# Interleaving the first two quarters, copying row terms within DRAM, and early homes for the output projection's tiles

### Which function is being tuned?

```python
proj = x @ w_in                                  # (8, 2048, 2048) @ (2048, 10280)
q, k, v, f_logit, z_att, z_ssd, xbc, dt_raw = split(proj)
# attention group: 8 heads x 128
F = cumsum(log_sigmoid(f_logit + b_forget), axis=1)
att = softmax(causal(q @ k.T * scale + F[t] - F[s])) @ v * silu(z_att)
# state-space group: 32 heads x 64, 8 groups of B and C with state 128
xs, B, C = split(silu(causal_depthwise_conv(xbc, conv_w, conv_b)))     # 4 taps
dt = softplus(dt_raw + dt_bias)
h_t = exp(dt_t * A) * h_{t-1} + dt_t * B_t x_t^T                       # in chunks of 128
y = C_t h_t + d_skip * xs
y = group_rmsnorm(y * silu(z_ssd)) * ssd_norm_w
out = layer_norm(alpha * x + concat(att, y) @ w_out)                   # w_out: (3072, 2048)
```

### What was edited?

The list scheduler gets a larger margin for TensorE's dependencies, other modelled durations, and two DMA streams. The input loads come in the order of `stream`; steps 0 and 1 are projected together (`first`), x of quarters 2 and 3 is loaded behind results of them, and later steps have another order of units. The row terms `arowd` are stored once and copied 15 times from DRAM to DRAM. The ring `xsf` has four buffers instead of two. Output weights go to fixed homes in order of release; the first mixture tile lies where the prologue's tiles were, x tiles 0 and 1 where quarter 3 of x was, and the residual is added in place, with four x tiles. `after` adds dependencies on buffers without taking them over. The last tile is normalised in quarters, with the scaling on ScalarE.

```diff
-        self.margin = {"pe": 0.45, "act": 0.05, "dve": 0.05, "pool": 0.05, "sp": 0.1}
+        self.margin = {"pe": 1.0, "act": 0.05, "dve": 0.05, "pool": 0.05, "sp": 0.1}
...
+        for b in after:
             if b.w is not None:
                 deps.add(b.w)
             deps.update(b.r)
...
-    XSF = ring(2, [128, 512], BF16, "xsf")
+    XSF = ring(NXSF, [128, 512], BF16, "xsf")
...
+    stream = ["fdt", (0, 0), (0, 1), "k", (0, 2), (0, 3), "xs0", "q", "xs1", (1, 0), (1, 1), (1, 2), (1, 3), "B", "C",
+              "tok0", "tok1", "tok2", "tok3"]
...
-        for c in range(4):
-            pairs.append((arowd[:, 4 * q + c, :, :].rearrange("k p l -> p k l"),
-                          cs[32:64, c * 128:(c + 1) * 128].unsqueeze(1).to_broadcast([32, 16, 128])))
-        DMA("sp", pairs, "row%d" % q, [bc], [b_row[q]], pr, 1310720, 150.0)
+        DMA("sp", [(arowd[0, 4 * q:4 * q + 4, :, :].rearrange("c p l -> p c l"),
+                    cs[32:64, :].rearrange("p (c l) -> p c l", c=4))], "row%d" % q, [bc], [b_row[q]], pr, 65536, 30.0)
+        pairs.append((arowd[1:16, 4 * q:4 * q + 4, :, :].rearrange("k c p l -> k (c p l)"),
+                      arowd[0:1, 4 * q:4 * q + 4, :, :].rearrange("k c p l -> k (c p l)").to_broadcast([15, 16384])))
+        DMA("sp", pairs, "rows%d" % q, [bc], [b_row[q]], pr, 1310720, 100.0)
...
+    first = [("fdt", 0), ("k", 0), ("xs0", 0), ("q", 0), ("xs1", 0), ("k", 1), ("xs0", 1), ("q", 1), ("fdt", 1),
+             ("xs1", 1), ("B", 0), ("B", 1), ("C", 0), ("C", 1)]
+    first += [("tok%d" % tt, q) for q in (0, 1) for tt in range(4)]
+    for n, (kind, q) in enumerate(first):
+        do_unit(kind, q, 0, q, due())
+    for j in range(4):
+        x_load(2, j, 60 + j, [BTr[0][1] if j < 2 else CTr[0][1]])
     for s in range(32):
         i, q = s // 4, s % 4
-        if q == 0 and i > 0:
-            pass
-        project(s, i, q)
-        if q == 3 and i < 7:
-            for k, nm in enumerate(names_of(i + 1)):
-                slab_load(nm, s * STEP + k * STEP / 10.0)
+        start[s] = T[0] - (4 * UNIT if s == 0 else 0)
+        if s >= 2:
+            kinds = ["k", "xs0", "q", "xs1", "tok0", "B", "tok1", "C", "tok2", "tok3"]
+            if i == 0:
+                kinds = ["fdt"] + kinds
+            elif q == 0:
+                kinds = ["k", "xs0", "q", "xs1", "B", "C", "tok0", "tok1", "tok2", "tok3"]
+            for kind in kinds:
+                t = due()
+                do_unit(kind, s, i, q, t)
+                if s == 2 and kind in ("k", "xs0", "q", "xs1"):
+                    x_load(3, ("k", "xs0", "q", "xs1").index(kind), t, [KT[2][1]])
+                if q == 3 and i < 7 and kind in FM:
+                    slab_load((kind, i + 1), t + 3)
+            T[0] += 4.5
+            if q == 3 and i < 7:
+                for j in range(4):
+                    slab_load(("tok%d" % j, i + 1), T[0])
...
+    homes = []
+    for k in range(2):
+        homes.append((extra[k], b_extra[k], pro_bufs, start[20]))
     for q in range(3):
         for j in range(4):
-            wb.append(at(xoff + (q * 4 + j) * 4096, [128, 2048], BF16, "wo"))
-            b_wb.append((b_xq[q][j], 28 * STEP + q * STEP + 42 + j * 8))
-    for k in range(NSLOT):
-        s = (slot_i[0] + k) % NSLOT
-        wb.append(slots[s])
-        b_wb.append((b_slot[s], 31 * STEP + k * 4 + 2))
-    for k in range(2):
-        wb.append(extra[k])
-        b_wb.append((b_extra[k], 28 * STEP))
-    order = [22, 23] + list(range(0, 22))
-    for kb in range(24):
-        w = order[kb]
-        DMA("pool", [(wb[w][:, :], wv[kb])], "wo%d" % w, [], [b_wb[w][0]] + (pro_bufs if w >= 22 else []), b_wb[w][1],
-            1 << 20)
-
-    mtr = [(at(coff + k * 6144, [128, 24, 128], BF16, "mT"), Buf("mT%d" % k)) for k in range(2)]
-    assert coff + 2 * 6144 <= cend
+            homes.append((at(xoff + (q * 4 + j) * 4096, [128, 2048], BF16, "wo"), b_xq[q][j], [], start[28 + q] + j))
+    for n, k in enumerate(("k", "xs0", "q", "xs1", "B", "C", "tok0", "tok1", "tok2", "tok3")):
+        homes.append((slots[SLOT_OF[k]], b_slot[SLOT_OF[k]], [], base - 60 + n))
+    wb = [h[0] for h in homes]
+    b_wb = [h[1] for h in homes]
+    for kb, (ap, buf, also, pr) in enumerate(homes):
+        DMA("pool", [(ap[:, :], wv[kb])], "wo%d" % kb, [], [buf], pr, 1 << 20, after=also)
...
+    mtr = [(at(poff + 2 * 4096, [128, 24, 128], BF16, "mT"), Buf("mT0")), (at(coff, [128, 24, 128], BF16, "mT"), Buf("mT1"))]
+    mtr.append((at(coff + 6144, [128, 24, 128], BF16, "mT"), Buf("mT2")))
...
+    xt = [(at(xoff + (12 + 2 * k) * 4096, [128, D], F32, "xt"), Buf("xt%d" % k)) for k in range(2)]
+    xt += [(at(o + k * 8192, [128, D], F32, "xt"), Buf("xt%d" % (2 + k))) for k in range(2)]
...
-        first = []
-        if t < 2:
-            first = conv_bufs
-        elif t == 2:
-            first = late_bufs
+        first = [pro_bufs, conv_bufs, conv_bufs][t] if t < 3 else []
...
+        first = [b_xq[3][0:2], b_xq[3][2:4], late_bufs, late_bufs][t] if t < 4 else []
...
+        grp = [(4 * j, 4 * j + 4) for j in range(6)]
+        if t == 0:
+            grp = [(4 * j, 4 * j + 4) for j in range(3)] + [(12, 14)] + [(j, j + 1) for j in range(14, 24)]
...
+            STT(r[:, ns], r[:, ns], ALPHA, banks[bk][:, :], ALU.mult, ALU.add, 512, [bkb[bk]], [br], tb + n * 5.2)
...
+            STT(mv[:, k, 3:4], mv[:, k, 0:1], -1.0, mv[:, k, 2:3], ALU.mult, ALU.mult, 1, [], [b_mv[k]], tb + 22)
+            bq = [Buf("rq%d" % j) for j in range(4)]
+            for j in range(4):
+                js = slice(j * 512, (j + 1) * 512)
+                rj = r[:, js]
+                ACT(rj, rj, AF.Identity, 512, [br, b_mv[k]], [bq[j]], tb + 22, bias=mv[:, k, 3:4],
+                    scale=mv[:, k, 2:3], nptr=2)
+                TT("dve", rj, rj, lng[:, js], ALU.mult, 512, [b_ln], [bq[j]], tb + 22)
+                TT("pool" if j == 1 else "dve", rj, rj, lnb[:, js], ALU.add, 512, [b_ln], [bq[j]], tb + 22 + 0.1 * j)
+                DMA("sp", [(out[t * 128:(t + 1) * 128, js], rj)], "outq%d" % j, [bq[j]], [], tb + 23, 1 << 18)
```

More of the change, by code:

```diff
@@ L93, in __init__, with op @@
         self.lastkey = {}
-        self.margin = {"pe": 0.45, "act": 0.05, "dve": 0.05, "pool": 0.05, "sp": 0.1}
-    def op(self, eng, fns, dur, reads=(), writes=(), prio=0.0, tail=0.06, key=None, nbytes=0, rate=300.0):
+        self.margin = {"pe": 1.0, "act": 0.05, "dve": 0.05, "pool": 0.05, "sp": 0.1}
+    def op(self, eng, fns, dur, reads=(), writes=(), prio=0.0, tail=0.06, key=None, nbytes=0, rate=300.0,
+           after=()):
         o = Op(len(self.ops), eng, fns, dur, tail, prio, key, nbytes, rate)
@@ L106, in op @@
         for b in writes:
+            if b.w is not None:
+                deps.add(b.w)
+            deps.update(b.r)
+        for b in after:
             if b.w is not None:
@@ L135, in schedule @@
         avail = {e: [] for e in ENGS}
-        dma_free = 0.0
+        dma_free = {"pool": 0.0, "sp": 0.0}
         def release(i):
@@ L183, in schedule @@
             if o.key is not None:
-                st = max(s + o.dur, dma_free)
-                dma_free = st + o.bytes / (o.rate * 1000.0)
-                o.fin = dma_free + 1.8
+                st = max(s + o.dur, dma_free[o.eng])
+                us = o.bytes / (o.rate * 1000.0)
+                if o.eng == "sp" and dma_free["pool"] > st:
+                    us += min(2.5 * us, dma_free["pool"] - st)
+                dma_free[o.eng] = st + us
+                o.fin = dma_free[o.eng] + 1.6
             else:
@@ L259, in emit @@
         self.nsems = len(sem_order)
+        self.sem_order = sem_order
         from contextlib import ExitStack
@@ L333, in make_wpack @@
     return wp
-CP_FIELDS = [("ident", 128), ("e127", 128), ("prm", 8), ("dskip", 32), ("convw", 128), ("convb", 32),
+CP_FIELDS = [("prm", 8), ("dskip", 32), ("convw", 128), ("convb", 32), ("ident", 128), ("e127", 128),
              ("rst", 512), ("normw", 2048), ("lng", 2048), ("lnb", 2048)]
@@ L383 @@
 NSLOT = 10
+NXSF = 4
 def build_program():
@@ L431, in build_program @@
     conv_bufs = [b for _, b in U + ACC]
-    cst = alloc([128, 456], F32, "cst")
+    cst = alloc([128, 200], F32, "cst")
     b_cst = Buf("cst")
@@ L483, in build_program @@
     b_tab = [Buf("tab%d" % q) for q in range(4)]
+    st6 = alloc([128, 2, 24], F32, "st6")
+    mv = alloc([128, 2, 4], F32, "mv")
     poff = cur[0]
@@ L487, in build_program @@
     rst = alloc([64, 512], F32, "rst")
+    idn = alloc([128, 256], F32, "idn")
+    b_idn = Buf("idn")
     b_rst = Buf("rst")
@@ L500, in build_program @@
     late_bufs += b_tab
-    pro_bufs = b_pt + [b_tokt, b_tmp2, b_rst, b_fdt]
+    pro_bufs = b_pt + [b_tokt, b_tmp2, b_rst, b_fdt, b_idn]
     assert cur[0] - poff >= 3 * 4096
@@ L530, in ACT @@
             kw["accum_out"] = accum
-        dur = 0.13 + 0.093 * nptr + n * 0.000833 + (0.19 if accum is not None else 0)
```

(159 more changed lines are left out.)

### What did one profiled run look like?

The page is one execution under the profiler, slowest core; times in us unless marked ns, Lnnn a source line. Parts: engine busy times, 40 slices in busy tenths (PEclk is TensorE's granted clock), DMA queues, the critical chain, the costliest instruction groups (busy, mean ns, idle before and its releaser), DMA issues.

```text
span 1813.0 us, 31889 instructions; the slowest of 8 cores (1774.5 to 1813.0 us)
## 1 busy us (share of the span) xinstructions
PE 1667.4 (92%) x9048; PEld 799.4 (44%) x9048; DVE 1153.1 (64%) x2338; ACT 858.0 (47%) x1958; POOL 887.0 (49%) x1380
## 2 busy tenths in 40 slices
PE   5879899999999999999999999999999549999996
PEld 2334445444444444444444444444444214444442
DVE  3357668768767877677777777776775224444544
ACT  2346666666566556656666665566665200000000
POOL 3045557666655665555556556555665303222221
PEclk9979999999999999999999999999999769999998
DMA  9973772274137215521642272255449845444431
GB/s 157 162 134 80 117 141 73 59 128 101 46 65 143 63 52 96 113 58 53 112 112 56 54 147 68 49 93 119 103 100 145 115 133 134 145 128 142 154 111 70
DMA packets 193262, 187.26 MB, mean 103 GB/s; under 512 B 126336, under 2 KB 152064, under 8 KB 188864
## 3 DMA queue, kind: packets, MB, share of 16 engines
q1 hardware_dynamic: 175664, 122.04, 26.4%
q0 software_dynamic: 17424, 63.18, 21.5%
HBM read 188.58 MB, written 34.60 MB: 123 GB/s over the span
## 4 chain that ended last, share of the span: by engine, by line
PE 58%; issue 12%; DVE 11%; DMA 5%; SPq 5%; POOL 5%; ACT 4%; DVEq 0%; POOLq 0%; another core or an unknown queue 0%; ACTq 0%
PE bank L521 58%; DVE acc L554 6%; SPq L578 3%; POOL t L543 2%; SPq L580 2%; DMA xq<-xT 1%; DMA xtok<-xsf 1%; ACT u L532 1%; POOL ss L543 1%; DMA mixd<-yn 1%; DVE xsf L554 1%; ACT acc L532 1%; DVE yn L554 1%; DVE BT L554 1%; DVE CT L554 1%
## 5 line engine op out<-in xcount | busy, mean ns | idle before, releaser
L521 PE MATMUL bank<-xq,slab 128*128 128x512 bf16 x3072 | 700.3, 380 | 2.1 <-ACT acc L532 1.8
L521 PE MATMUL bank<-slab,xq 128*128 128x512 bf16 x2048 | 501.0, 384 | 8.4 <-ACT acc L532 4.8
L521 PEld LDWEIGHTS bank<-xq,slab 128*128 128x128 bf16 x3072 | 296.4, 98 | 338.6 <-issue 18.2
L554 DVE SCALAR_TENSOR_TENSOR acc<-u,cw,acc 128x512 f32<-128x512 f32 x384 | 337.6, 892 | 16.0 <-ACT acc L532 6.7
L521 PEld LDWEIGHTS bank<-slab,xq 128*128 128x128 bf16 x2048 | 197.1, 99 | 209.5 <-issue 20.9
L532 ACT ACTIVATE dec<-rowb,nb 128x128 bf16<-128x128 f32 x512 | 202.9, 400 | 45.3 <-PE bank L521 27.1
L521 PE MATMUL bank<-wo,mT 128*128 128x512 bf16 x768 | 181.8, 386 | 0.0
L543 POOL TENSOR_TENSOR xdd<-xtok,dtde 128x256 bf16<-128x256 bf16 x120 | 83.4, 696 | 174.0 <-PE bank L521 101.2
L532 ACT ACTIVATE P<-bank,boff 128x512 bf16<-128x512 f32 x192 | 132.0, 688 | 72.5 <-PE bank L521 69.8
L521 PE MATMUL bank<-slab,mT 128*128 128x512 bf16 x640 | 149.0, 379 | 0.2 <-issue 0.2
L554 DVE SCALAR_TENSOR_TENSOR rr<-xt,bank 128x512 f32<-128x512 f32 x64 | 43.9, 686 | 146.0 <-PE bank L521 145.7
(11 more groups left out here) (99 smaller groups left out, 2150.1 us busy)
## 6 DMA issues: line engine op xcount, KB each, us to landing
slab<-wpack POOLq DMA_DIRECT2D x80, 512.0 KB, 7.6
rowb<-arowd SPq DMA_DIRECT2D x128, 256.0 KB, 3.7
xt<-x_tok SPq DMA_DIRECT2D x16, 1024.0 KB, 5.2
out<-rr SPq DMA_DIRECT2D x15, 1024.0 KB, 3.9
xq<-xT POOLq DMA_DIRECT2D x16, 512.0 KB, 62.0
gbc<-growd SPq DMA_DIRECT2D x32, 256.0 KB, 4.3
mixd<-yn SPq DMA_DIRECT2D x128, 64.0 KB, 2.4
wo<-w_out POOLq DMA_DIRECT2D x12, 512.0 KB, 11.6
```

What stands on the lines that cost most here:

```text
L521: fns.append(lambda e, o=o, a=a, b=b, s=s, t=t: e.matmul(o, a, b, start=s, stop=t))
L554: return p.op("dve", [lambda e: e.scalar_tensor_tensor(out=o, in0=a, scalar=s, in1=b, op0=op0, op1=op1)], dve_us(n, nptr), reads, writes, ...
```

### How long did it take before?

| | |
|---|---|
| median of 3 runs | 1807.08 us (1802.14 to 2036.93) |
| profiled execution | 1814.53 us |
| span of its slowest core, fastest core | 1813.0 us, 1774.5 us |
| TensorE (PE) busy | 1667.4 us, 92% |
| VectorE, ScalarE, GpSimd busy | 1153.1, 858.0, 887.0 us |
| DMA, mean | 103 GB/s |

### Did it help?

The kernel now needs 3.5% less time.

The changed kernel took 1745.22 us (median of 4 runs, 1742.58 to 1801.27) against 1808.77 us; the ratio is 0.9654, with a 95% interval of 0.9621 to 0.9687. Medians, here and in the experiments, are over all runs, while runs in which one die showed a lower granted clock, such as that of 1801.27 us, are left out of the ratios. The profiled execution took 1743.37 us. Its cores took 1717.9 to 1741.8 us.

What follows compares the result with a forecast made beforehand. The prediction took TensorE, busy 1667.4 of 1813.0 us, to bound the kernel. Its terms, 18 + 32 + 5 + 2 = 57 us, led from 1807 to 1750 us, 8 times in 10 between 1728 and 1779 us.

Steps and rivals of the forecast that it cites:

- Opening: Up to about 136 us: one row-term store with DRAM copies, and two interleaved quarters, gain about 18 us of TensorE idle time.
- Hand-over to the output projection: From 1400 to 1480 us: new tile homes lift waits for first mixture and residual tiles, about 32 of 41.6 us.
- Steady middle: Between opening and hand-over: new unit order and larger scheduling margin may move a few microseconds either way; 2 us gained.
- Tail: Last tile, whose second half waits 2.8 us for its own store: quarters and ScalarE's share give about 5 us.
- The way to be slower: In 30 remaining steps TensorE waits for late ScalarE and VectorE results: 90 us lost, 1840 us; slower by over 2%: 0.04.

### Why the total was right and the terms were not

The forecast was 1750 us in a range of 1728 to 1779; 1745 us was measured. The total came out by luck: two terms that were too large and two that were too small cancelled. Below, the stretches are shares of TensorE's matmul columns, and their times are medians over the eight cores.

**Main cause.** The gain comes from the new order of a step's units and from the new places of the output section's tiles. These two alone, put into the kernel before, took 1753.9 us against 1808.7, about 54 of the 63 us. The order of units alone took 1771.7 us, the output section alone 1783.3 us; by their ratios they gain 39 and 27 us, 66 in sum, and together 54, since both remove waits at the same hand-over.

**Opening, forecast 18 us: wrong.** The step was that interleaved quarters and the cheaper row terms would turn TensorE's idle time there into work. Up to 15% of the columns the kernel before took 304 us and the changed one 301 us. With the order of loads and quarters of before put back into the changed kernel it took 1740.4 us, no longer than with interleaving. The sync queue's 22 us of row-term issues did go: the copy within DRAM is issued in under 1 us. The transposes of B behind them were then issued 17 to 19 us earlier, but they landed 4 to 6 us later. Before, on core 1 (a stretch with the engines' busy times, the granted clock, the DMA share and GB/s; the sync queue's issues; then the landing of the two transposes of B):

```profile
45.00:90.00 45.00, 39.56 (x178) 16.34 (x176) 14.76 (x30) 18.16 (x30) 1.94 (x6) 1.00 1.03 161
...
60.60 25.92 SPq L578 DMA_TRANSPOSE xtok<-xsf  x1
86.62 11.87 SPq L578 DMA_TRANSPOSE btok<-BT  x2
...
DMA to landing us min/median/max: 5.0/9.9/14.8
```

and changed, on core 0:

```profile
41.95 0.90 SPq L594 DMA_DIRECT2D arowd<-arowd  x1
...
69.41 16.84 SPq L592 DMA_TRANSPOSE btok<-BT  x2
...
105.88 0.37 PE L535 MATMUL bank<-xdd,btok 128*128 128x256 bf16 x1 [17.86 <-DMA btok<-BT]
...
DMA to landing us min/median/max: 30.0/33.1/36.2
```

Before, they were issued at 86.6 and 97.1 us and landed at 101.5 and 102.0; changed, at 69.4 and 77.9 us, and landed at 105.6 and 107.9. Both times that is about where the loads of x in flight end: the last of them landed at 100.4 us before and, with x of quarter 2 issued from 69.9 us on, at 107.6 us in the changed kernel. On all eight cores it was the same: before, 100 to 104 us for the transposes and 99 to 102 us for the loads' end, then 103 to 110 and 107 to 110 us. Until then the DMA engines had no room in either kernel (busy share 1.03 and 1.14 from 45 to 90 us). The forecast counted a queue's issue time and not the landing. The Trainium skill, DMA: Bandwidth & Descriptors, "Issuing engines are not separate DMA queues", says that transfers from all issuing engines run on the same 16 DMA engines and interleave; the landings at 101 to 108 us, as the loads of x end, agree with that. The copies within DRAM are the lesser suspect: on every core their packets had ended by 72 us, over 30 us before the transposes landed. Neither was tried alone.

The 3 us that the opening did gain need not come from interleaving. The larger scheduling margin alone took the kernel before from 304 to 296 us up to 15% of the columns; the changed kernel with the old order of loads took 298 us. Two more kernels with the opening and the order of units of before took 305 us.

**Hand-over to the output projection, forecast 32 us: right place, partly wrong reason, too small for the metric.** The median core gained 36 us from 75 to 85% of the columns, but the slowest core went from 221 to 165 us. The 15.9 us wait for the first mixture tile was not on every core: in the kernel before it was 15.9 and 17.2 us on two cores, 2.3 and 3.2 us on two more, and absent on four. The cores that have it are the ones that set the time. The 25.7 us wait, on all cores 22.8 to 25.7 us, was read as the residual tile's late load. It was VectorE, stopped 29.0 us by the load of the third mixture tile. That load had claimed all late buffers as its own output, and the first statistics lay in the same space. Moving only the two small statistics tiles took 1790.9 us, about 17 us less, and left a wait of 10 us, in which VectorE stood for the layer norm's weights and for the next tile's claim on that space. The row named VectorE's result as TensorE's releaser, and it was not followed to what VectorE itself waited for.

**Steady middle, forecast 2 us: far too small.** From 15 to 75% of the columns it gained 23 us, and the order of units alone 22; some 15 of these are idle time of TensorE (32 us before, 17 us after, median core), the rest mostly busy time. Before, four convolution units came in a row. TensorE then waited 10 or 11 times, 16 to 18 us in all, for C's convolution on VectorE between 300 and 1300 us. With `k` and `q` between the first two, and token units around B and C, those waits vanish. On core 0 its listed waits over that stretch fall from 31 to 10 us; on core 3 only from 28 to 25 us, since waits for ScalarE's `P` grew there to 20.5 us. In the kernel before TensorE was busy 1016 of the 1050 us from 300 to 1350; the forecast took that as bound and put no price on the 34 us that were left. The larger scheduling margin is another way to these microseconds, but not the cause: alone it gained 8 us here and cost 13 us in the whole, and the order of units reaches 22 of the 23 us without it.

**Tail, forecast 5 us: nothing.** The step was that a last tile in quarters, with ScalarE's share, would end the kernel sooner. From the start of the last matmul to the end it is 16.2 us before and 17.1 us after. The work itself did get shorter. The last store landed 15.9 us after the start of the last matmul before and 12.3 us after it in the changed kernel. But before, the span ended 0.3 us after that landing, and now 4.8 us after it, on seven cores of eight (4.5 us on the other). What ends last is GpSimd (core 0):

```profile
1730.88 1.58 POOL L557 TENSOR_TENSOR xt<-xt,lnb 128x512 f32<-128x512 f32 x1 [2.81 <-DVE xt L557]
```

The change put the add of the second quarter on GpSimd. In the records of the trace GpSimd's closing DRAIN instruction ends 9.15 us after that add, at 1741.6 us, and the span ends 0.2 us later; the last store had landed at 1737.0 us. Before, GpSimd's last instruction was the small one for the statistics, its DRAIN ended 8.66 us after that, at 1808.7 us, and VectorE and the stores hid it. Every core of every kernel here with the new tail ends that way, and none with the old one. With that add on VectorE the end would come about 4 us sooner; this is an estimate from these times, and no run tried it.

**The way to be slower**, an order fixed from modelled durations that puts TensorE behind late results of ScalarE and VectorE at 3 us a step, did not come: the margin alone shortened the middle by 8 us. It made the kernel 13 us slower all the same, through the first mixture tile's load at the hand-over, which cost 28.8 to 35.5 us on four cores. In the whole change that load no longer waits for the convolution's buffers.

**Still open:** the last 8 to 9 us between those two parts and the whole change, and what the copy within DRAM is worth alone. With the old order of loads and that copy, the first 5% of the columns took 115.5 us instead of 125.0, and the next 10% took 3.6 us more than before; to 15% that is no better than the larger margin alone without the copy.

### What carries over to other kernels?

When a wait names another engine, follow it to what that engine waits for; here a dependency that only protected memory, claimed as a write by a load, cost more than the load itself. A transfer issued earlier helps only if it lands earlier. The end of a kernel is set by the engine that finishes last, its closing instructions included. The metric is the slowest core, so look at a stage's waits on all cores before pricing it. A nearly full engine can still yield twenty microseconds, if a list of its waits shows the same short wait at every step.

### What did the runs show of the hardware?

In one execution of the kernel before, the hand-over took 196 to 198 us on four cores, 211 on two and 220 to 221 on two. The two slowest waited 15.9 and 17.2 us for one transposing load, the two between 2.3 and 3.2 us for it and 7.5 and 8.8 us for a transpose of `xs`.

A transpose issued on the sync queue of the kernel before at 97.1 us, as the loads of x ended, landed 5.0 us later; one issued at 60.6 us, while they ran, landed 40.4 us later. Such an issue can hold the queue itself: that one took 25.9 us, and the two of B in the changed kernel 16.8 us together. In the trace's DMA records each copy of the row terms within DRAM is 15 packets of 65,536 bytes that take 4.2 to 4.7 us each on average (in the opening, by core), beside load packets of 4,096 bytes with a median of 0.32 us.

GpSimd's closing DRAIN instruction ended 8.66 us after the engine's last instruction on every core of seven kernels here, and 9.15 us after it in the changed one. An instruction put on GpSimd near the end can so set the end of a kernel.
